# Low parts of the gate/up operands moved from GpSimd to VectorE, and the token sums formed ahead of their split

**Profiler page.** One profiled execution on the slowest core, in us unless ns is written; L12 is line 12 of the kernel. 1 busy time (PEld: TensorE's weight loads), 2 busy tenths in 40 slices (PEclk: granted clock), 3 DMA queues, 4 the chain that ended last, 5 costly groups with the idle time before them and its releaser, 6 DMA issues.

```text
span 990.1 us, 14987 instructions
## 1 busy us (share of the span) xinstructions
PE 951.8 (96%) x5651; PEld 828.5 (84%) x5651; DVE 554.2 (56%) x1054; ACT 423.2 (43%) x730; POOL 532.2 (54%) x606
## 2 busy tenths in 40 slices
PE   9999999999999999999999999969999999999997
PEld 8878877778888887788888988749899998988886
DVE  2764444499554335574487555887767777611114
ACT  5333324365563263254556444344443434433332
POOL 5762441366226362122231265668899999876562
PEclk9999999999999999999999999989999999999999
DMA  7473233112262350510411022432222333032312
GB/s 230 125 190 88 79 124 96 43 43 64 86 212 78 100 168 1 192 43 1 129 65 43 8 79 85 130 111 91 86 86 86 102 131 109 1 128 86 104 68 85
DMA packets 74761, 93.46 MB, mean 94 GB/s; under 512 B 15333, under 2 KB 53778, under 8 KB 74689
## 3 DMA queue, kind: packets, MB, share of 16 engines
q1 hardware_dynamic: 74256, 91.91, 29.1%
q10 hardware_dynamic: 432, 0.59, 0.2%
HBM read 90.09 MB, written 7.12 MB: 98 GB/s over the span
## 4 chain that ended last, share of the span: by engine, by line
PE 75%; DVE 10%; POOL 8%; ACT 3%; issue 3%; DMA 1%; DVEq 0%; SPq 0%; POOLq 0%; ACTq 0%
PE psum L1351 45%; PE psum L1412 7%; PE psum L1692 6%; POOL WR L2747 6%; PE psum L1652 4%; PE psum L1667 3%; POOL XT L2747 2%; PE psum L1744 1%; PE psum L1478 1%; PE psum L1618 1%; PE psum L1720 1%; PE psum L1734 1%; ACT WR L1872 1%; POOL WR L2736 1%; PE psum L1705 1%
## 5 line engine op out<-in xcount | busy, mean ns | idle before, releaser
L2736 POOL TENSOR_TENSOR WR<-RAW,WR 128x256 fp32r<-128x256 f32 (+3 forms) x392 | 312.9, 825 | 374.1 <-ACT WR L1850 374.1
L1351 PE MATMUL psum<-WR,XT 128*128 128x512 f32 (+3 forms) x1620 | 390.7, 387 | 1.1 <-ACT R L1023 0.7
L1351 PEld LDWEIGHTS psum<-WR,XT 128*128 128x128 f32 x1620 | 286.2, 189 | 51.4 <-issue 4.1
L1850 ACT ACTIVATE WR<-RAW 128x512 fp32r<-128x512 f32 (+3 forms) x196 | 116.0, 609 | 153.1 <-PE psum L1351 139.9
L1351 PE MATMUL psum<-WR,TT 128*128 128x512 f32 x528 | 120.3, 390 | 1.7 <-POOL WR L2736 1.7
L1351 PEld LDWEIGHTS psum<-WR,TT 128*128 128x128 f32 x528 | 99.0, 188 | 22.8 <-POOL WR L2736 2.3
L2022 ACT ACTIVATE prob<-prob,st 128x512 f32<-128x512 f32 (+2 forms) x112 | 58.5, 545 | 92.0 <-DVE st L2406 82.9
L1412 PE MATMUL psum<-TT,WR 128*128 128x256 f32 x648 | 80.9, 283 | 0.0
L1412 PEld LDWEIGHTS psum<-TT,WR 128*128 128x128 f32 x648 | 79.1, 192 | 0.0
L1692 PEld LDWEIGHTS psum<-ones_up,probT 128*128 128x128 f32 x536 | 70.7, 191 | 7.1 <-issue 1.3
L1692 PE MATMUL psum<-ones_up,probT 128*128 128x128 f32 x536 | 72.7, 275 | 0.1
(11 more groups left out here) (292 smaller groups left out, 1318.9 us busy)
## 6 DMA issues: line engine op xcount, KB each, us to landing
RAW<-in_w_in_dram SPq DMA_DIRECT2D x13, 1024.0 KB, 5.3
RAW<-in_w_gate_up_dram SPq DMA_DIRECT2D x24, 512.0 KB, 5.0
RAW<-in_w_down_dram SPq DMA_DIRECT2D x11, 1024.0 KB, 5.0
RAW_B<-in_w_gate_up_dram SPq DMA_DIRECT2D x20, 512.0 KB, 5.5
RAW<-in_w_out_dram SPq DMA_DIRECT2D x8, 1024.0 KB, 5.2
RAW<-in_w_in_dram SPq DMA_DIRECT2D x13, 512.0 KB, 4.8
rep_scratch<-rows_scratch SPq DMA_DIRECT2D x12, 320.0 KB, 6.5
RAW<-in_w_in_dram SPq DMA_DIRECT2D x4, 768.0 KB, 4.3
```

What stands on the lines that cost most here:

```text
L1351: last = pe.matmul(outp, stationary(x), moving(y), start=start and n == 0, stop=stop and n == 2)
L1850: act.activation(WR[:, s % RING, 0, 0:w], RAW[:, raw_half[g], q, 0:w], ACT.Copy).then_inc(w_hi, 1)
L2736: last = pool.tensor_tensor(WR[:, s % RING, 1, lo:hi], RAW[:, raw_half[g], q, lo:hi], WR[:, s % RING, 0, lo:hi].bitcast(F32), ALU.subtract)
```

**Timings so far.**

- time, median of 3 runs: 992.08 us (991.72 to 993.21)
- the profiled execution: 991.87 us, span 990.1 us, granted clock 0.996
- TensorE busy: 951.8 us, 96% of the span
- VectorE busy: 554.2 us, 56%
- ScalarE busy: 423.2 us, 43%
- GpSimd busy: 532.2 us, 54%
- sevenths on TensorE (L1412): first at 668.8 us, last at 861.7 us
- chain that ended last, GpSimd's share from 600 to 960 us: L2747 into WR 15.4%, into XT 4.5%

**Task.**

```python
def swiglu_ffn(h, w_gate_up, w_down):
    gate, up = jnp.split(jnp.einsum("bsd,df->bsf", h, w_gate_up), 2, axis=-1)
    return jnp.einsum("bsf,fd->bsd", jax.nn.silu(gate) * up, w_down)
# d = 1024, f = 2816
```

**Change tried.**

`LO_BY_DVE` lists which of the seven operands of a chunk get their low part on VectorE; the others get it on GpSimd. It goes from two to five, so GpSimd keeps A11 and A12 (operands 0 and 4). The step "token" is divided: "token" forms a sum on VectorE, and "token_split" has ScalarE's high part and VectorE's low part. The first three sums are formed at the end of the first plain chunk, their splits and the fourth sum follow one to three steps later, and operands 1 and 2 are made one step earlier.

```diff
-LO_BY_DVE = (1, 3)
+LO_BY_DVE = (1, 2, 3, 5, 6)
@@ make_timeline
             if c == 0 and k == 7:
-                tl.extend([("token", 0), ("token", 1)])
-            if c == 1 and k < 2:
-                tl.append(("token", 2 + k))
+                tl.extend([("token", 0), ("token", 1), ("token", 2)])
+            if c == 1 and k == 1:
+                tl.append(("token_split", 0))
+            if c == 1 and k == 2:
+                tl.extend([("token_split", 1), ("token_split", 2), ("token", 3)])
             if c == 1 and k == 3:
-                tl.append(("ev", "gu", 0))
+                tl.extend([("ev", "gu", 0), ("token_split", 3)])
                 forms(1)
                 tl.append(("operand", 0))
-            if c == 1 and k == 5:
+            if c == 1 and k == 4:
                 forms(2)
                 tl.append(("operand", 1))
-            if c == 1 and k == 6:
+            if c == 1 and k == 5:
                 forms(3)
                 tl.append(("operand", 2))
@@ ScalarE
-                elif what == "token":
+                elif what == "token_split":
                     i = step[1]
                     act.wait_ge(token_done, i + 1)
@@ VectorE
                     i = step[1]
                     to = formed[TOKEN_IN[i]][:, :, :]
+                    if i:
+                        dve.wait_ge(token_done, i)
...
+                elif what == "token_split":
+
+                    i = step[1]
+                    to = formed[TOKEN_IN[i]][:, :, :]
                     dve.wait_ge(token_done, i + 1)
                     dve.wait_ge(token_hi, i + 1)
                     dve.tensor_tensor(TT[:, TOKEN_AT[i], :, 1, :], to, TT[:, TOKEN_AT[i], :, 0, :].bitcast(F32), ALU.subtract).then_inc(token_lo, 1)
```

**After the run.** Run time went down by 1.1%.

The kernel takes 981.47 us after the change (median of 4 runs, 981.43 to 981.61) against 991.91 us before (median of 4 runs, 991.72 to 993.21): a ratio of 0.9893, 95% interval 0.9877 to 0.9909, which is 10.4 us less. The profiled span goes from 990.1 to 979.7 us. Nearly all of it lies between the plain chunks and the end of the sevenths: TensorE's last run of plain products starts at 618.31 us in the trace before and at 618.04 us in the trace after, and the first product behind the sevenths starts at 852.59 us instead of 863.05, 10.46 us earlier. Of these, 2.69 us have been gained by the start of the second seventh (669.10 us instead of 671.79), and 7.77 us come behind it.

What follows compares the result with a forecast made beforehand. The prediction took GpSimd's low parts to bound the sevenths; from 992.1 us it took 9 us for the sevenths and 6 us for the token steps, giving 977 us, with 971 to 984 in 8 cases of 10.

Steps and rivals of the forecast that it cites:

- GpSimd sets its pace: Among the sevenths, GpSimd, busy 23.91 of 25 us, about 20.6 us a chunk or 4.1 us per low part, is the bound.
- I count 9: In the sevenths, 1.3 us of waiting a chunk goes: nine chunks could give 12 us, of which 9 are counted.
- left nearly full: VectorE among the sevenths: 14.9 us a chunk plus three low parts, 4.4 us, makes 19.3 us, still below 20.2.
- The forecast way to slower: VectorE's single in-order queue takes 2 us more a chunk; nine chunks add 18 us, the start gives 6 back: 1004 us.
- I count 6 us: Second plain chunk to first seventh: with sums formed first, weight splits go ahead; 6 of 9.6 us of TensorE idle time go.
- VectorE's sums, scaling and first forms: At the start of the sevenths, these must be done before the sevenths run on, so only 6 of 9.6 us count.
- the 8.2 forecast: Among the sevenths, taking three of five low parts away leaves GpSimd near 8.2 us a chunk.

**Why the prediction was right in total, and wrong in a step.**

The time, 981.5 us, lies within the forecast range (971 to 984), 4.5 us above the forecast of 977. The two sources were the right ones and both were counted too large: 9 us for the sevenths, which brought 7.8 us with the low parts moved alone (984.08 against 991.87 us), and 6 us for the token steps, which brought 2.2 us alone (989.71 us).

**The main cause.** The kernel is faster because the low parts of operands 5 and 6 no longer stand in a row on GpSimd for whose end seventh 0 of the next chunk waited. Four slots hold the operands, so operand 4 can be started only when seventh 0 is done; its high part came 1.1 to 1.6 us later still (759.14 and 780.82 us, with seventh 0 done near 758.0 and 779.2), behind the silu of the chunk before. GpSimd then did the low parts of 4, 5, 6 and of the next chunk's 0 one after the other (760.26 to 776.16 us in the trace before), and seventh 0 of the next chunk started at 776.30, right behind them. With the low part of operand 5 alone moved to VectorE the kernel took 985.55 us against 992.01, 6.5 of the 7.8 us that moving all three brings; with that of operand 2 alone, which isn't in the row, it took 994.14 us against 991.87, a loss. A chunk of seven went from 21.63 to 20.67 us by the change. Operand 6 was not moved alone, and 5 and 6 were not moved without 2. No run had another number of slots: their part is read from the code and the traces.

**The step that failed: "GpSimd sets its pace", read from its busy time.** The prediction took GpSimd's 23.91 busy us of 25 as the bound and 4.1 us a low part as what each move takes off it. The busy share was true and wasn't the cause: with operand 2 moved GpSimd was busy 18.63 of 25 us and the kernel slower, with operand 5 moved it was busy 21.14 of 25 us and the kernel 8.6 us faster than that. One of its five low parts, that of operand 2, lay in time in which GpSimd would have waited for operand 4's high part. Of the three low parts moved, those of operands 5 and 6 stood in the row and that of operand 2 did not. That the choice had the right ones in it was luck, as far as the prediction's reasoning goes, and so the forecast came out near. The Trainium skill, in "Perfetto Trace Analysis", section "Identifying the Most-Contended Engine", says to take the engine with the highest occupancy and optimize it first. Among the sevenths that is GpSimd by a little (23.73 of 25 us over 700 to 825 us, TensorE's matmuls 23.48), and the runs agree only in part, since which operation was taken off it decided and not how much. The same page's section "Optimization Strategy" has the reader find the gaps on an engine and what they wait for; done for TensorE's gaps ahead of seventh 0, that leads to the row.

**"I count 9" for the sevenths.** The 1.3 us of waiting a chunk were read rightly as an average over the first five chunks; over four chunks with a steady pace it was 1.47 us (21.63 less 7 x 2.88), of which 0.96 us went and 0.51 us stays. What stays is one wait at seventh 4: operand 4's high part is written behind the silu of the chunk before (ScalarE waited 3.23 us for VectorE ahead of that silu), and its low part on GpSimd then takes 5.60 us (774.94 to 780.54 us, seventh 4 at 780.68). Giving GpSimd operand 5 in place of 4 moved the wait to seventh 5 and cost 4.4 us (985.9 us, 21.01 us a chunk), so it is this kind of lag, not operand 4, that remains.

**VectorE "left nearly full".** It didn't fill. Over 700 to 825 us it was busy 82% (103.1 of 125 us) instead of 72% (90.2), which is 17.1 us a chunk and not 19.3. Before it was 15.6 us; three low parts of 1.34 us were added, and the rest of its work got about 2.6 us shorter. The prediction had said that it should get shorter, and had counted nothing for it. The forecast way to slower, 2 us more a chunk for VectorE's queue, didn't come; a small form of it is the silu that waits.

**"I count 6 us" for the token steps.** The splits did go ahead: the gaps of 4.65, 1.30 and 3.35 us shrank to 0.33 us twice. But the idle time was moved and not removed: before, the gaps up to the first seventh were 10.9 us with its own 1.60, after it was 10.4 us, of which 9.78 us stand in one piece before the first seventh. What was won there is the stretched work: from the start of the run (618.31 and 618.04 us) to the last plain product TensorE was busy 39.6 us before (24.75 + 4.45 + 3.06 + 7.37) and 36.3 after (30.25 + 3.02 + 3.02) for the same number of matmuls, so the first seventh started 4.1 us earlier. Behind the long gap that seventh was slow in its turn, 1.4 us. The granted clock goes with both: it was 0.65 and 0.77 in the rows of 4.45 and 7.37 us before, 1.00 in the row of 3.02 us at 648.62 us after, and 0.64 in the slow seventh (664.76 to 669.10 us). So part of each slow stretch ran at the lower of the clock's two levels, 1.2 GHz in place of 2.4.

What held the first seventh had no term of its own in the forecast: operand 0, a plain weight block, had its high part at 657.62 us in ScalarE's queue, behind a silu that waited 8.0 us for VectorE, and its low part until 664.6 us on GpSimd. With that step put ahead of the scaling (VectorE's reading of the first plain products), the first seventh started 6.0 us earlier, and the kernel took 979.93 us, 1.5 us less: VectorE's scaling and first low parts, and GpSimd's low part of operand 4, then hold the sevenths up to the fifth. The prediction had named VectorE's sums, scaling and first forms as a limit; they limit more than was allowed for.

**What to carry to other kernels.**

Where operands go through a few slots, look for the row of operations between a slot coming free and the product that frees the next one, and count what stands in that row. A busy share says how full an engine is, not which of its operations are in the row: here moving one that stood outside cost 2.3 us, and moving one that stood in it gained 6.5.

When a change closes gaps on the engine that matters, add up all the gaps up to the next fixed point, before and after: here 10.9 us became 10.4, only in another place. And a step that is ready should not stand in an engine's queue behind one that waits: here operand 0's step ahead of the scaling gained 1.5 us.

**What was not expected of the hardware.**

VectorE's and GpSimd's operations took longer beside each other, on both sides. VectorE's sum of two 128x1024 blocks took 1.454 us on average with GpSimd nearly always busy and 1.214 us after. GpSimd's low part of operand 4 took 5.60 us (774.94 to 780.54 us), with three VectorE operations of 1.2 us beside it that read two blocks of SBUF (the on-chip memory that holds the operands) each; that of operand 0 took 3.82 us (from 781.63), with one such operation beside it and others that read PSUM. So the two low parts of this chunk cost GpSimd 9.4 us and not the 8.2 forecast. The Trainium skill, in "SBUF — State Buffer", section "Who interferes with whom", states that a VectorE instruction with two inputs in SBUF contends with a GpSimd instruction that reads SBUF; these durations agree, though no run took the operations of one engine away and left the other's as they were.

After an idle time of 1.60 us TensorE ran the first seventh at its usual pace (2.95 us to the next, granted clock 1.00). After 3.22 us of idle time, in the kernel with the low parts alone, it needed 4.36 us (clock 0.63), and after 9.78 us 4.34 us in the kernel after (0.64) and 5.15 us in that with the token steps alone (0.51). The length of the idle time alone doesn't tell it: with only operand 2's low part moved, a seventh at 690.83 us needed 4.39 us (0.63) after an idle time of 1.75 us.
